# Reordering the loads of a chunked mLSTM cell, with a third PSUM bank for its state products

## The diff under test

SyncE issues the loads of chunk b + 4 directly behind the store of sample b, and so ahead of the wait for that store that stands before the load of state b + 2; before, they stood behind that wait and behind the gates. The loads of the output weights are placed between other loads at a head's start. One of each chunk's four prompt-state products goes to a third bank, `pm[1]`, which also holds the transposed output of a chunk. Half of the output product's second tile is moved ahead of the last transposition.

```diff
-    U_ = [ps[1][:, 0, :], ps[1][:, 1, :]]
+    U_ = [ps[1][:, 0, :], ps[1][:, 1, :], pm[1][:, :]]
...
+    THIRD = [4 * c + 2 if c < 2 else 8 * c - 2 for c in range(NP)]
+    U_BANK, U_FREE, last_user, turn = [], [], [0, 0, 0], 0
+    for u in range(NU):
+        U_BANK.append(2 if u in THIRD else turn)
+        if u not in THIRD:
+            turn = 1 - turn
+        U_FREE.append(last_user[U_BANK[u]])
+        last_user[U_BANK[u]] = u + 1
...
         state_load(0)
+        w_load(0)
         state_load(1)
-        for j in range(3):
-            w_load(j)
         chunk_load(sp, h, 2)
         chunk_weights(sp, h, 2)
+        w_load(1)
+        w_load(2)
         chunk_gates(sp, h, 2)
+        chunk_load(sp, h, 3)
+        chunk_weights(sp, h, 3)
         for b in range(DECB):
-            if b + 3 < NP:
-                chunk_load(sp, h, b + 3)
-                chunk_weights(sp, h, b + 3)
             sp.wait_ge(sem("c_done"), due(NU * h + u_samp(b, 3) + 1))
             sp.dma_start(state(o["sample_mlstm_c"], b), scs[b % 2][:, :, :]).then_inc(sem(f"sc_out{b % 2}"), 16)
+            if b + 4 < NP:
+                chunk_load(sp, h, b + 4)
+                chunk_weights(sp, h, b + 4)
             if b + 2 < DECB:
                 state_load(b + 2)
...
             wait_apart(pe, sem("u_mul"), NCH * h + c)
+            if c < NP:
+                pe.wait_ge(sem("c_done"), NU * h + THIRD[c] + 1)
...
-            pe.wait_ge(sem("c_done"), NU * h + u - 1)
-            pe.matmul(U_[u % 2], kwz[b % 2][:, k * P:(k + 1) * P], v3r[:, :], start=True, stop=True)\
+            pe.wait_ge(sem("c_done"), NU * h + U_FREE[u])
+            pe.matmul(U_[U_BANK[u]], kwz[b % 2][:, k * P:(k + 1) * P], v3r[:, :], start=True, stop=True)\
...
-                pe.wait_ge(sem("c_done"), due(NU * h + u - 1))
+                pe.wait_ge(sem("c_done"), NU * h + U_FREE[u])
+                if U_BANK[u] == 2:
+                    pe.wait_ge(sem("u_mul"), NCH * h + c)
...
         out_part(0, (0, 1))
+        pe.wait_ge(sem("c_done"), NU * h + NU)
+        out_part(1, (0,))
         back(NCH - 1)
-        pe.wait_ge(sem("c_done"), NU * h + NU)
-        out_part(1, (0, 1))
+        out_part(1, (1,))
```

More of the change, by code:

```diff
@@ L1971, in cell_pe @@
                 u = u_tile(c, k)
-                pe.wait_ge(sem("c_done"), due(NU * h + u - 1))
+                pe.wait_ge(sem("c_done"), NU * h + U_FREE[u])
+                if U_BANK[u] == 2:
+                    pe.wait_ge(sem("u_mul"), NCH * h + c)
                 for i, (w, v) in enumerate(((kh, vh), (kh, vl), (kl, vh))):
-                    last = pe.matmul(U_[u % 2], w[r][0:n, k * P:(k + 1) * P], v[r][0:n, :], start=(i == 0), stop=(i == 2))
+                    last = pe.matmul(U_[U_BANK[u]], w[r][0:n, k * P:(k + 1) * P], v[r][0:n, :], start=(i == 0), stop=(i == 2))
                 last.then_inc(sem("u_ready"), 1)
@@ L2164, in sample_state @@
             dve.wait_ge(sem("u_ready"), due(NU * h + u + 1))
-            dve.scalar_tensor_tensor(scs[b % 2][:, k, :], scs[b % 2][:, k, :], hbc[:, 1, NP + b:NP + b + 1], U_[u % 2],
+            dve.scalar_tensor_tensor(scs[b % 2][:, k, :], scs[b % 2][:, k, :], hbc[:, 1, NP + b:NP + b + 1], U_[U_BANK[u]],
                                      ALU.mult, ALU.add).then_inc(sem("c_done"), 1)
@@ L2237, in prompt_state @@
             dve.wait_ge(sem("u_ready"), due(NU * h + u + 1))
-            U = U_[u % 2]
+            U = U_[U_BANK[u]]
             if c == 0:
```

## What the kernel has to compute

```python
def step(carry, xs):
    C, n, m = carry
    ...
    s = jnp.einsum('bthd,bjhd->btjh', qc, kc) * w_intra
    num = jnp.einsum('btjh,bjhd->bthd', s, vc) + w_inter[..., None] * jnp.einsum('bthd,bhde->bthe', qc, C)
    ...
    h = num / jnp.maximum(jnp.abs(den), jnp.exp(-m_t))[..., None]
    ...
    C_new = decay[..., None, None] * C + jnp.einsum('bjhd,bjhe->bhde', kc * wk[..., None], vc)
```

## Where the time went without the edit

| what | before |
| --- | --- |
| time, median of 3 | 2194.21 us |
| the profiled execution's own time | 2199.19 us |
| its span in the trace | 2197.3 us |
| TensorE (PE) busy | 2106.9 us (96%) |
| VectorE (DVE) busy | 1053.1 us (48%) |
| GpSimd (POOL) busy | 580.7 us (26%) |
| state loads: 32 of 1024 KB, issue to landing | 5.6 us |
| state stores: 32 of 1024 KB, issue to landing | 5.8 us |

### Profiler output for the unedited kernel

How to read it: one execution, slowest core, us unless ns; L and a number is a source line. 1 busy time by engine, 2 the same in 40 slices (tenths; PEclk the granted TensorE clock), 3 DMA queues, 4 the chain that set the end, 5 groups by cost and what they waited for, 6 DMA issues and landing times. The chain is left out here.

```text
span 2197.3 us, 32521 instructions
## 1 busy us (share of the span) xinstructions
PE 2106.9 (96%) x12833; PEld 1839.7 (84%) x12833; DVE 1053.1 (48%) x1839; ACT 769.8 (35%) x1610; POOL 580.7 (26%) x607
## 2 busy tenths in 40 slices
PE   5999989999999999999999999999999999999999
PEld 4999987778899999999999999988559659659658
DVE  6312237855655503551345135326763773863872
ACT  3103657853333322332233222223431431431431
POOL 3000005642321000110011001001760860860860
PEclk8999998999999999999999999999999999999999
DMA  6541122004442132213222321334786675675672
GB/s 217 74 95 39 39 53 88 1 4 135 142 109 89 63 145 80 86 62 139 89 71 77 129 90 69 119 95 132 239 293 175 198 251 141 204 240 145 200 255 83
DMA packets 321885, 272.18 MB, mean 124 GB/s; under 512 B 57958, under 2 KB 268454, under 8 KB 321651
## 3 DMA queue, kind: packets, MB, share of 16 engines
q1 hardware_dynamic: 308430, 223.78, 34.1%
q10 hardware_dynamic: 13304, 46.32, 6.5%
HBM read 168.89 MB, written 102.11 MB: 123 GB/s over the span
## 5 line engine op out<-in xcount | busy, mean ns | idle before, releaser
L385 DVE TENSOR_TENSOR sb_wlo<-sb_wraw,sb_whi 128x1024 fp32r<-128x1024 f32 x106 | 138.4, 1305 | 293.6 <-ACT sb_whi L380 287.7
L380 ACT ACTIVATE sb_whi<-sb_wraw 128x1024 fp32r<-128x1024 f32 x106 | 112.0, 1058 | 414.9 <-PE ps L401 347.1
L401 PE MATMUL ps<-sb_h1h,sb_whi 128*128 128x358 f32 x1056 | 231.9, 327 | 0.0
L401 PE MATMUL ps<-sb_h1h,sb_wlo 128*128 128x358 f32 x1056 | 231.7, 327 | 0.0
L401 PE MATMUL ps<-sb_h1l,sb_whi 128*128 128x358 f32 x1056 | 230.5, 326 | 0.0
L401 PEld LDWEIGHTS ps<-sb_h1h,sb_whi 128*128 128x128 f32 x1056 | 182.4, 189 | 2.0 <-issue 1.8
L401 PEld LDWEIGHTS ps<-sb_h1l,sb_whi 128*128 128x128 f32 x1056 | 182.6, 189 | 0.0
L401 PEld LDWEIGHTS ps<-sb_h1h,sb_wlo 128*128 128x128 f32 x1056 | 182.5, 189 | 0.0
L1074 POOL COPY sb_ctail<-sb_xr 128x3 f32<-128x3 f32 x16 | 3.0, 187 | 662.6 <-DVE sb_xr L1221 662.6
L401 PE MATMUL ps<-sb_hh,sb_whi 128*128 128x358 f32 x480 | 117.1, 353 | 14.1 <-DVE sb_hl L423 10.9
L1952 PE MATMUL pm<-sb_cst,sb_qs 128*128 128x512 f32 x256 | 130.0, 596 | 0.1
(11 more groups left out here) (424 smaller groups left out, 4797.0 us busy)
## 6 DMA issues: line engine op xcount, KB each, us to landing
sb_scs<-state_mlstm_c SPq DMA_DIRECT2D x32, 1024.0 KB, 5.6
sample_mlstm_c<-sb_scs SPq DMA_DIRECT2D x32, 1024.0 KB, 5.8
sb_wraw<-mlstm_w_in SPq DMA_DIRECT2D x48, 512.0 KB, 3.9
sb_wraw<-swa_w_in SPq DMA_DIRECT2D x20, 512.0 KB, 3.8
scratch_gb<-sb_st ACTq DMA_DIRECT2D x16, 537.0 KB, 4.1
scratch_v<-sb_st ACTq DMA_DIRECT2D x16, 537.0 KB, 2.9
scratch_q<-sb_st ACTq DMA_DIRECT2D x16, 537.0 KB, 2.9
scratch_k<-sb_st ACTq DMA_DIRECT2D x16, 537.0 KB, 2.9
```

The source lines that it names most:

```text
L380: act.activation(whi[q][:, :], wraw[q][:, :], ACT.Copy).then_inc(sem("w_hi"), 1)
L385: dve.tensor_tensor(wlo[q][:, :], wraw[q][:, :], whi[q][:, :].bitcast(F32), ALU.subtract)\
L401: last = pe.matmul(ps[s][:, g, 0:GRP], w[:, kk, c * P:(c + 1) * P], x[:, kk, g * GRP:(g + 1) * GRP], start=(kk == 0 and i == 0), stop=(kk ...
```

## Forecast, written ahead of the run

The prediction took SyncE's queue as the limit before, and nearly full transfers at 12.15 us per chunk after. Savings of 15 us from the loads and 1 us from the bank gave 2194 - 16 = 2178 us; predicted 2179, range 2167 to 2193 us.

## Measured

Change in run time: -1.5%.

The changed kernel takes 2160.7 us (median of 5 executions, 2158.3 to 2166.15) against 2191.47 us (2190.05 to 2198.58); the ratio is 0.9847, 95% interval 0.9828 to 0.9865.

A forecast was written before the change was run, and what follows sets the result against it.

The forecast's parts named there:

- which wait limits: Cell stage, chunks 2 to 8: SyncE's wait for a state's store, 6.3 us of each 12.77 us turn, holds the chain.
- the danger: SyncE's queue: loads waiting for GpSimd's weighted keys delay the next state's load, 1 us in 24 turns, 2218 us; slower 0.08.
- 12.15 us per turn: Cell stage after the change: time taken per chunk with nearly full transfers, instead of 12.77 us.
- 11.4 us of transfers per chunk: Cell stage: DMA engines busy 0.88 of a 13 us window, so nearly full.
- 11.86 us of compute: Cell stage: what TensorE and VectorE need per chunk, read from the statistics of chunks 1 and 2.
- The saving by the loads: Cell stage: loads moved into the store's wait save 0.6 us x 6 turns x 4 heads = 15 us.
- the 24 turns that the prediction priced: Cell stage: 6 turns from chunk 2 to chunk 8 in each of 4 heads, 0.6 us saved in each.
- 1 us in all: Third bank: removes TensorE's bank waits, 1.0 us in the second head, but little shows while transfers limit.
- the other two moves: Moved output weights change no sum of bytes; moving half the second output tile fills no gap seen; no saving counted.

## Looking back

### Why the prediction was wrong

**The cause of the outcome.** A turn is the time from one chunk's row statistics to the next's. In the kernel before, SyncE waited for a sample state's store to land, 5.6 us a time, before it could issue the next chunk's loads, and seven turns of the second head took 88.47 us. With the loads issued into that wait they took 82.97 us, 11.85 us each, and with the third PSUM bank besides, which spares TensorE a wait for VectorE to empty a bank, 79.74 us. Of the whole kernel, which took 2196.38 us on the chip of these runs, the moved loads alone leave 2171.36 us, the bank alone 2193.58 us, both together 2162.29 us. The loads bring about three quarters of the gain, the bank, which pays little without them, the rest.

**Right: which wait limits.** That the chain ran through SyncE's queue, and that the chunk's loads belong into the store's wait, held. SyncE's waits for the store fell from 134.4 to 39.7 us over the four heads. The Trainium skill says why such a wait has this reach: in "DMA: Bandwidth & Descriptors", section "Anatomy of one DMA — SWDGE (gpsimd) path", which is written of another issuing engine, a wait on a semaphore happens on the issuing sequencer, not in the DMA engines. The trace of the kernel before agrees for SyncE: its queue issued nothing during these 134.4 us.

**Right: the danger was small.** That the loads might stand waiting for GpSimd's weighted keys and delay the next state's load was given as the way to a slower kernel. That wait cost SyncE 5.5 us in 14 waits, at most 0.9 us, while it had 165.7 us in hand before the stores.

**Wrong: 12.15 us per turn, "not 11.86", because the transfers limit.** The prediction worked out 11.4 us of transfers per chunk (a DMA share, the profile's mean busy share of the DMA engines, of 0.88 in a 13 us window) and 11.86 us of compute, and then put a margin of 0.3 us on top of the larger. No row bore that margin. With the moved loads alone the turns took 11.85 us at a DMA share of 0.94 to 1.01, and with the bank 11.39 us at 0.92 to 1.07, all with the same bytes. Nor were the 11.4 us a time that a turn cannot undercut: share times length came to 10.5 to 12.2 us in turns of 11.4 us, and with 0.5 MB more to copy per turn to 15 us in turns of 13.7 and 13.9 us. The saving by the loads was put at 15 us and measures 23.8 us in the turns (357.4 - 333.5, before rounding). Of these, 21.5 us lie in the 24 turns that the prediction priced; 2.4 us lie in the first head's turn ahead of them, where TensorE's wait for a chunk's loads fell from 3.45 to 1.08 us.

**Wrong: "1 us in all" for the third bank.** This term measured 10.2 us in the turns (333.5 - 323.3), and two steps failed in it. The first is again the transfers, which were to hide the gain and did not. The second is its price: it was read from TensorE's wait row, 1.0 us for six waits in the second head, about 0.16 us each. But a matmul's end is modelled 0.39 us behind its start while the next starts 0.23 us behind it, so the row hides part of every stall. TensorE's timeline in the kernel before, from the last product of the second bank to the first in the reused one:

```profile
1733.79 0.39 PE L1974 MATMUL ps<-sb_vl,sb_kh 128*128 128x512 f32 x1
1734.02 0.40 PE L1974 MATMUL ps<-sb_vh,sb_kl 128*128 128x512 f32 x1
1734.56 0.50 PE L1974 MATMUL ps<-sb_vh,sb_kh 128*128 128x512 f32 x1
1734.90 0.40 PE L1974 MATMUL ps<-sb_vl,sb_kh 128*128 128x512 f32 x1
```

And after, where this product goes to the third bank:

```profile
1743.60 0.39 PE L1990 MATMUL ps<-sb_vl,sb_kh 128*128 128x512 f32 x1
1743.83 0.40 PE L1990 MATMUL ps<-sb_vh,sb_kl 128*128 128x512 f32 x1
1744.06 0.39 PE L1990 MATMUL pm<-sb_vh,sb_kh 128*128 128x512 f32 x1
1744.29 0.39 PE L1990 MATMUL pm<-sb_vl,sb_kh 128*128 128x512 f32 x1
```

From start to start the second and third of these matmuls lie 0.54 us apart before and 0.23 us after, and the next one starts 0.34 us later instead of 0.23: together 0.42 us in this turn, close to the 0.46 us by which the turns shortened (11.85 to 11.39). The wait of TensorE's weight loads (PEld) for the same release was in the trace before, in the second head, and would have shown that more than 1 us was at stake, an upper bound since weight loads overlap the matmuls:

```profile
PEld ps L1974 <- DVE sb_cst L2242: 6.2, 16, 0.6
```

The same misreading made 11.86 us look like a floor of compute: this turn still held a stall that the change itself took away. What stayed hidden in the 11.39 us, the runs do not show.

**Right within the noise: the other two moves bring nothing.** With the output weights' loads and the output product's order put back the ratio was 0.984 against 0.9847, within the intervals. The weights' place is not quite nothing: in one turn of the first head TensorE waited 4.68 us for a chunk's loads with the weights' loads in their old place and 2.08 us with the new one.

### What to carry to other kernels

Where an in-order queue waits for a store's landing, put the next loads that do not need that store ahead of the wait: here this was worth 25.7 us of 2196 for a change of order alone. Where one limit hides another, the parts of a change do not add: the bank was worth 4.4 us by itself and about 10 us once the queue no longer limited, so price a change against the turn as its companions leave it. Price a stall of TensorE from start to start of its matmuls, against a stretch without one. And where two floors lie close together, as 11.4 and 11.86 us did here, a margin on top of the larger one needs a row that bears it.

### What the runs showed of the hardware

The DMA share is no ceiling at 1.0: turns ran at 1.07 with 307 to 325 GB/s, and with the extra copies at 1.10 with 291 GB/s. A share of 0.88 therefore did not say how much shorter the turn could become. A copy within DRAM took about twice the engines' time per byte of the other transfers (75 us for 10.5 MB against 758 us for 223.8 MB, an estimate).

TensorE's clock fell at the end of three of the four heads after the change, where it had not before. For the first head, from the sample update's last product to the output product, after the change and then the second head before (the same ten matmuls):

```profile
1627.35:1631.76 4.41, 4.41 (x10) 1.32 (x10) 2.05 (x4) 0.63 (x1) 1.48 (x2) 0.61 1.02 409
```

```profile
1804.11:1806.90 2.79, 2.79 (x10) 1.07 (x10) 1.97 (x4) 0.00 (x0) 0.72 (x1) 1.00 0.19 75
```

The mean granted clock was 0.61, so the lower of the two levels, 1.2 GHz, for most of the stretch, and it cost 1.6 us (4.41 against 2.79). Over the three heads the last turn was 10.67, 10.67 and 10.4 us long against 9.03 us in the second head, which kept the full clock: 4.7 us of the gain given back. Between chunks 1 and 8 the clock fell in one turn, the first head's from chunk 1 to 2: its mean was 0.89 there, and TensorE was busy 13.19 us instead of 11.4 us.

The idle time ahead does not tell these cases apart. Ahead of the fall in the first head TensorE had sat idle for 0.88 and 0.16 us between products; in the second head of the same kernel it did so for 0.89 and 0.16 us and kept the full clock, as it did before the change with 0.81 and 0.16 us. In the turn from chunk 1 to 2 it had waited 2.08 us, and before the change 3.45 us without a fall. The first head before the change also had the same DMA share of 1.02 in its last turn at the full clock. At the heads' ends the fall showed in two of four heads both with the bank alone and with the two main parts (mean clock 0.50 to 0.61 over 4.4 us), in none with the copies added, and in none with the loads alone. In the first head's turn from chunk 1 to 2 the mean was 0.81 to 0.89 in all four kernels with the third bank, and 1.00 before the change and with the loads alone. Why the clock fell, and why only with the third bank, was not tried and stays open.
